# Late squares, residual stores by tile, and a feed-forward norm whose roots are taken on tokens

### What does this kernel compute?

```python
x_mid = x + gt_a * (concat([y_ret, y_mla]) @ w_out)
x = x_mid + gt_f * sq_relu_mlp(modulate(rms_norm(x_mid, g_ffn), sh_f, sc_f), w_ff1, w_ff2)
return rms_norm(x, g_final)            # end of the first block

h_res = concat([meta, x])              # 16 + 1024 tokens
for li in range(2):                    # second block
    h = rms_norm_2(h_res, norm_gain[li])
    f_in, q, k, v, gate = split(h @ w_in[li])
    ...                                # Fourier mixing, rotary, differential attention
    h_res = h_res + y @ w_out[li]
# rms_norm: x * rsqrt(mean(x * x) + eps) * g;  modulate(h, shift, scale) = h * (1 + scale) + shift
```

### Which lines change?

The norm ahead of the feed-forward takes its sums with the squares as the stationary operand and two columns of ones, so they land by token on 128 partitions by 8. Root and reciprocal act on those 8 columns. The result is multiplied into identity matrices, and a product with the matrix of ones spreads it into two PSUM banks, where the scaling reads it. The last square isn't accumulated but summed as a second operand. The shift is added inside the rounding and again inside the rest; the kept tile is shifted later. Ahead of both input projections the squares of the last tile (in the first also two more of another kind) move into the projection's first tiles, with sums at steps 4, 6 and 7 of 8 and all roots after the tiles. The next weights are split earlier, some into buffers of their own. The residual ahead of the second layer is stored tile by tile and waited for in the next phase. The scaling of the residual in the first layer goes by halves of the tokens. In the rotary part of the head norms, loads and arithmetic come one weight tile later.

```diff
--- before.py
+++ after.py
@@ -814,14 +807,37 @@
     def open_tiles(self):
         self.s_hi, self.s_lo, self.s_lsum, self.s_lroot, self.s_lrec, self.s_turned, self.s_rc, self.s_e = self.sems(
             "hi", "lo", "late_sum", "late_root", "late_reciprocal", "root_turned", "root_copied", "eps")
+        self.s_lsq, self.s_lacc, self.s_lxsq, self.s_lxacc = self.sems("late_sq", "late_acc", "late_x_sq", "late_x_acc")
         self.n = KD
-        self.sum_turns = {0: (0, 1), 2: (2,), 3: (3,), 5: (4,)}
-        self.root_turns = {2: (0, 1), 3: (2,), 4: (3,), 6: (4,)}
+        self.sum_turns = {4: (0, 1), 6: (2, 3), 7: (4,)}
+    def square_at(self, act, m, s, first):
+        if not (isinstance(m, int) and m == KD - 1):
+            super().square_at(act, m, s, first)
+    def accumulate_at(self, dve, m, s, first):
+        if not (isinstance(m, int) and m == KD - 1):
+            super().accumulate_at(dve, m, s, first)
+    def squares_act(self, act, n):
+        if n == 2:
+            act.activation(self.sq[(KD - 1) % 2][:], self.parts[0]["src"](KD - 1), ACT.Square).then_inc(self.s_lsq, 1)
+    def sums_dve(self, dve, n):
+        if n == 2:
+            dve.wait_ge(self.s_lsq, 1)
+            dve.tensor_tensor(self.acc[0][:], self.acc[0][:], self.sq[(KD - 1) % 2][:], ALU.add).then_inc(self.s_lacc, 1)
+    def wait_sums(self, pe, j):
+        if j == 0:
+            pe.wait_ge(self.s_lacc, 1)
     def sums_at(self, pe, q):
         jobs = self.jobs()
         for j in self.sum_turns.get(q, ()):
             if j < len(jobs):
+                self.wait_sums(pe, j)
                 if j >= 2:
                     pe.wait_ge(self.s_lroot, j - 1)
...
@@ -836,11 +852,10 @@
             for cols, gain in self.spans(n):
                 last = act.activation(p["out"](n)[0][:, cols], p["src"](n)[:, cols], ACT.Copy, scale=gain)
             last.then_inc(self.s_hi, 1)
-            for j in self.root_turns.get(n, ()):
-                if j < len(jobs):
-                    _, dst, eps = jobs[j]
-                    act.wait_ge(self.s_lsum, j + 1)
-                    act.activation(dst, self.k.ps[:, 6 + j % 2, 0:dst.shape[-1]], ACT.Sqrt, bias=eps, scale=1.0 / DM).then_inc(self.s_lroot, 1)
+            self.squares_act(act, n)
+        for j, (_, dst, eps) in enumerate(jobs):
+            act.wait_ge(self.s_lsum, j + 1)
+            act.activation(dst, self.k.ps[:, 6 + j % 2, 0:dst.shape[-1]], ACT.Sqrt, bias=eps, scale=1.0 / DM).then_inc(self.s_lroot, 1)
     def tiles_dve(self, dve):
         p = self.parts[0]
...
@@ -960,16 +977,44 @@
             dve.wait_ge(self.s_accx, m)
             dve.tensor_tensor(self.rx[:], self.rx[:], self.sq_x[m % 2][:], ALU.add).then_inc(self.s_accx, 1)
-    def split_hi(self, act, s, raw, wh):
+    def split_hi(self, act, s, raw):
         act.wait_ge(self.s_w[s], 16)
-        act.activation(wh[:, s, :], raw[:, s, :], ACT.Copy).then_inc(self.s_whi, 1)
-    def split_lo(self, dve, s, raw, wh, wl):
+        act.activation(self.first[0][s], raw[:, s, :], ACT.Copy).then_inc(self.s_whi, 1)
+    def split_lo(self, dve, s, raw):
         dve.wait_ge(self.s_whi, 2 - s)
-        dve.tensor_tensor(wl[:, s, :], raw[:, s, :], wh[:, s, :].bitcast(F32), ALU.subtract).then_inc(self.s_wlo, 1)
+        dve.tensor_tensor(self.first[1][s], raw[:, s, :], self.first[0][s].bitcast(F32), ALU.subtract).then_inc(self.s_wlo, 1)
     def spans(self, n):
         return [(slice(0, META), self.parts[0]["gain"](n)), (slice(META, L2), self.both[:, n:n + 1])]
+    def squares_act(self, act, n):
+        last, res = KD - 1, self.k.res
+        if n == 2:
+            act.activation(self.sq_join[last % 2][:, 0:META], res[:, last, 0:META], ACT.Square)
+            act.activation(self.sq_join[last % 2][:, META:], self.x(last), ACT.Square, scale=self.root[:, last:last + 1]).then_inc(self.s_lsq, 1)
+        if n in (3, 4):
+            m = n + 3
+            act.activation(self.sq_x[m % 2][:], self.x(m), ACT.Square).then_inc(self.s_lxsq, 1)
+    def sums_dve(self, dve, n):
+        if n in (2, 3):
+            if n == 3:
+                dve.wait_ge(self.s_lsq, 1)
+                dve.wait_ge(self.s_lacc, 1)
+            dve.tensor_tensor(self.R[:], self.R[:], self.sq_join[n % 2][:], ALU.add).then_inc(self.s_lacc, 1)
+        if n == 4:
+            dve.wait_ge(self.s_lxsq, 1)
+            dve.tensor_tensor(self.rx[:], self.rx[:], self.sq_x[0][:], ALU.add).then_inc(self.s_lxacc, 1)
+    def wait_sums(self, pe, j):
+        if j == 0:
+            pe.wait_ge(self.s_lacc, 2)
+        if j == 3:
+            pe.wait_ge(self.s_lxacc, 1)
+            pe.wait_ge(self.s_lxsq, 2)
     def jobs(self):
...
@@ -991,25 +1036,31 @@
     def dve(self, dve, m):
         norm = self.norm
-        if m == 1:
-            dve.wait_ge(norm.s_lroot, 3 + len(norm.cx))
-            for a, w in norm.cx:
-                dve.reciprocal(norm.rx[:, a:a + w], norm.rx[:, a:a + w]).then_inc(self.s_r, 1)
-        if m == 2:
-            dve.wait_ge(self.s_r, len(norm.cx))
+        if m in (1, 2):
+            c, (a, w) = m - 1, norm.cx[m - 1]
+            dve.wait_ge(norm.s_lroot, 3 + m)
+            dve.reciprocal(norm.rx[:, a:a + w], norm.rx[:, a:a + w]).then_inc(self.s_r, 1)
+        if m in (2, 3):
+            a, w = norm.cx[m - 2]
+            dve.wait_ge(self.s_r, m - 1)
             for q in range(KD):
-                dve.scalar_tensor_tensor(out=norm.x(q), in0=norm.x(q), scalar=norm.k.vec[:, V_GFIN + q:V_GFIN + q + 1],
-                                         in1=norm.rx[:], op0=ALU.mult, op1=ALU.mult).then_inc(self.s_scaled, 1)
+                x = norm.x(q)[:, a:a + w]
+                dve.scalar_tensor_tensor(out=x, in0=x, scalar=norm.k.vec[:, V_GFIN + q:V_GFIN + q + 1],
+                                         in1=norm.rx[:, a:a + w], op0=ALU.mult, op1=ALU.mult).then_inc(self.s_scaled, 1)
     def sp_last(self, sp):
         for q in range(KD):
-            sp.wait_ge(self.s_scaled, q + 1)
+            sp.wait_ge(self.s_scaled, KD + q + 1)
             sp.dma_start(self.spill[:, q, :], self.norm.k.res[:, q, :]).then_inc(self.s_kept, 16)
         sp.wait_ge(self.s_kept, 16 * KD)
+def per_slot(t):
+    return [t[:, s, :] for s in (0, 1)]
 def gemm(nc, k, name, w_rows, MT, KT, xh, xl, chunks, evac_act=None, evac_dve=None, preloaded=False, then=None, load=None, norm=None,
-         follow=None, store_tile=None, side=None, first_raw=None, ahead=None, split_first=None, split_next=False, chunks_at=None, late=None):
+         follow=None, store_tile=None, side=None, first_raw=None, ahead=None, split_first=None, split_next=None, chunks_at=None, late=None, stored=None):
...
@@ -1088,23 +1142,22 @@
                 if side:
                     side.sp_first(sp)
                 loop(sp, body)
+                if split_next is not None:
+                    for s in slots:
+                        sp.wait_ge(w_lo[s], NI)
+                        sp.dma_start(n_raw[:, s, :], n_rows(s)).then_inc(n_in[s], 16)
                 if store_tile:
                     store(NI - 1)
-                    sp.wait_ge(s_stored, MT * 16)
-                if split_next:
-                    for s in slots:
-                        sp.wait_ge(w_lo[s], NI)
-                        sp.dma_start(n_raw[:, s, :], n_rows(s)).then_inc(n_in[s], 16)
-                elif then:
+                    if not stored:
+                        sp.wait_ge(s_stored, MT * 16)
+                if split_next is None and then:
                     for s in slots:
                         sp.wait_ge(w_lo[s], NI)
                     fetch_first(sp, k, then)
                 if side:
                     side.sp_last(sp)
-                if follow:
-                    follow.keep(sp)
             @block.scalar
             def _(act):
...
@@ -1129,6 +1182,10 @@
                             side.act(act, i * 2 + s)
                         act.wait_ge(done[s], i + 1)
+                        if split_next is not None and last and s not in own:
+                            act.wait_ge(n_in[s], 16)
+                            act.activation(nh[s], n_raw[:, s, :], ACT.Copy).then_inc(n_hi[s], 1)
                         if evac_act:
                             evac_act(act, i * 2 + s, s, i, bank(i * 2 + s, s), freed[s], first)
                         if follow:
...
@@ -1137,13 +1194,12 @@
                             follow.square_at(act, i * 2 + s, s, first)
                         if not last:
                             hi(s, i + 1, False)
+                        if split_next is not None and last and s == 0:
+                            for x in own:
+                                act.wait_ge(n_in[x], 16)
+                                act.activation(nh[x], n_raw[:, x, :], ACT.Copy).then_inc(n_hi[x], 1)
                 loop(act, body)
-                if split_next:
-                    for s in slots:
-                        act.wait_ge(n_in[s], 16)
```

(154 more changed lines are left out.)

20 lines of the change are left out of this document (8 added, 12 removed).

### What did one profiled run look like?

The page is one execution under the profiler, slowest core; times in us unless marked ns, Lnnn a source line. Parts: engine busy times, 40 slices in busy tenths (PEclk is TensorE's granted clock), DMA queues, the critical chain, the costliest instruction groups (busy, mean ns, idle before and its releaser), DMA issues. The chain is left out here.

```text
span 2850.8 us, 35833 instructions
## 1 busy us (share of the span) xinstructions
PE 2650.0 (93%) x14397; PEld 2271.8 (80%) x14397; DVE 1441.8 (51%) x2011; ACT 1054.3 (37%) x1846; POOL 455.5 (16%) x283
## 2 busy tenths in 40 slices
PE   6999868999979999999989999999997999989899
PEld 2877666998767888888879999778897998678887
DVE  5743672434367666666667222257633522336652
ACT  4312453444153333343352222267622222136640
POOL 0012201432000000000000000069700000008740
PEclk8999989999989999999999999999998999999999
DMA  5541101001211111111112132323022114133212
GB/s 229 187 138 39 30 16 56 1 1 51 68 41 42 60 52 37 60 60 45 44 55 104 49 76 63 89 57 74 10 105 107 45 41 103 28 104 80 46 74 89
DMA packets 66562, 189.46 MB, mean 66 GB/s; under 512 B 7904, under 2 KB 26720, under 8 KB 65376
## 3 DMA queue, kind: packets, MB, share of 16 engines
q1 hardware_dynamic: 66400, 187.22, 21.7%
HBM read 146.79 MB, written 16.97 MB: 57 GB/s over the span
## 5 line engine op out<-in xcount | busy, mean ns | idle before, releaser
L2528 DVE SCALAR_TENSOR_TENSOR res<-ps,gates,res 128x1024 f32<-128x1024 f32 x120 | 148.6, 1279 | 100.0 <-PE ps L2658 100.0
L1843 DVE TENSOR_REDUCE da_negmax<-ps 128x1 f32<-128x1040 f32 x136 | 168.0, 1237 | 34.4 <-PE ps L1697 27.8
L2382 ACT ACTIVATE wo_wh<-ff_raw 128x512 fp32r<-128x512 f32 x120 | 75.3, 628 | 281.8 <-DVE ff_raw L2497 114.2
L1828 POOL TENSOR_TENSOR da_E<-da_E,da_F 128x1040 f32<-128x1040 f32 x68 | 163.8, 2409 | 5.7
L1740 PE MATMUL ps<-da_aT,v 128*128 128x128 f32 (+1 forms) x1224 | 159.2, 276 | 0.7 <-ACT qk L1800 0.7
L2658 PE MATMUL ps<-ff_h_hi,wo_wh 128*128 128x512 f32 x512 | 157.8, 389 | 1.4 <-DVE res L2528 1.3
L2658 PE MATMUL ps<-ff_h_lo,wo_wh 128*128 128x512 f32 x512 | 157.6, 389 | 0.0
L2658 PE MATMUL ps<-ff_h_hi,wo_wl 128*128 128x512 f32 x512 | 157.6, 389 | 0.0
L1740 PEld LDWEIGHTS ps<-da_aT,v 128*128 128x128 f32 x1224 | 152.1, 197 | 1.1 <-ACT qk L1800 1.1
L1826 POOL TENSOR_SCALAR da_F<-da_F,da_mixed 128x1040 f32<-128x1040 f32 x68 | 77.4, 1138 | 460.2 <-DVE da_mixed L1854 459.6
L861 POOL MEMSET h_hi<- 128x112 f32 x2 | 0.4, 194 | 902.0 <-POOLq L65 902.0
(11 more groups left out here) (519 smaller groups left out, 6539.4 us busy)
## 6 DMA issues: line engine op xcount, KB each, us to landing
ff_raw<-w_ff SPq DMA_DIRECT2D x48, 512.0 KB, 3.5
ada_w<-w_ada SPq DMA_DIRECT2D x16, 1024.0 KB, 7.6
ff_raw<-w_in SPq DMA_DIRECT2D x20, 512.0 KB, 3.7
pf_raw<-w_in SPq DMA_DIRECT2D x20, 512.0 KB, 3.6
wo_raw<-w_out SPq DMA_DIRECT2D x18, 512.0 KB, 4.6
st_q<-st_q_rounded SPq DMA_DIRECT2D x32, 260.0 KB, 5.0
ada_w<-w_ada SPq DMA_DIRECT2D x4, 2048.0 KB, 16.9
ff_down_raw<-w_ff SPq DMA_DIRECT2D x16, 512.0 KB, 3.5
```

The lines of the kernel that those rows point to most:

```text
L1828: pool.tensor_tensor(e, e, f, ALU.add).then_inc(s_A, 1)
L1843: dve.tensor_reduce(nm[:, n % 4:n % 4 + 1], window(n), AX.X, ALU.max, negate=True).then_inc(s_nm, 1)
L2382: act.activation(ring(wh, i), src, ACT.Copy).then_inc(s_hi, 1)
L2528: last = dve.scalar_tensor_tensor(out=res[:, m, :], in0=k.ps[:, b:b + 2, :].rearrange("p c w -> p (c w)"), scalar=gate[:, m:m + 1], in1=re ...
```

### How fast was the old version?

| what | us |
|---|---|
| time, median of 3 runs | 2854.81 (2846.01 to 2857.57) |
| the profiled execution: its time / its span | 2852.61 / 2850.8 |
| TensorE busy (matmul) | 2650.0, 93% of the span |
| VectorE, ScalarE busy | 1441.8 (51%), 1054.3 (37%) |
| granted TensorE clock, mean | 0.964 of full speed |
| sums of the norm ahead of the feed-forward, TensorE x4 | 3.78 |
| scale, shift, rounding, rest of one tile of it | 1.28, 1.15, 1.06, 1.23 |
| one input tile of the first input projection: ScalarE, VectorE | 0.29 + 1.13, 0.24 + 1.28 |
| the same tile on TensorE: six groups of three matmuls | groups start 0.475 apart, 2.85 in all |

### What was predicted before the run?

TensorE was taken to bound nearly all of the kernel, except at three joints; 6 + 5.3 + 12.3 = 23.6 us saved gave 2831 us, between 2821 and 2841.

### Faster or slower?

Faster: a run takes 1.3% less time than it did.

The changed kernel takes 2817.76 us (median of 6, 2813.16 to 2819.44) against 2854.51 us; the ratio is 0.9873, with a 95% interval of 0.9858 to 0.9887. On another chip the same pair gave 2820.19 us against 2849.4 us, 0.9898 (0.9876 to 0.9919).

What follows compares the result with a forecast made beforehand.

Steps and rivals of the forecast that it cites:

- right joints: Three places where one phase hands the residual to the next: feed-forward's norm, first and second input projections; together 23.6 us.
- The later rotary stage I count as zero.: Head norms' rotary part in the input projections: moving its loads and arithmetic later was counted as zero gain.
- Squares and additions that hide behind the products: Both input projections: a tile costs ScalarE and VectorE 1.1 to 1.5 us each, TensorE 2.85, so moved work hides.
- 0.5 us lost to late sums in the first projection: First input projection: sums that now stand among the products cost 0.5 us, taken off the 5.8 us saved.
- The strongest way to the other side: Both projections: late roots and halved scaling hold first evacuations, row stores delay weight loads; 12 us each, about 2856 us.
- The norm ahead of the feed-forward, 6 us: Feed-forward's norm: small sums, tiny root and reciprocal, one exposed spread product; phase closes near 804, shift leaves first tile's chain; 6 us.
- Into the first projection, 5.8 us: End of feed-forward: squares, additions and splits move elsewhere, one 1.28 us update is left, phase ends near 1483.7; saves about 5.8 us.
- Into the second projection, 12.3 us: Ahead of the second layer: stores by tile, not waited for, start the phase near 2177.5; 12.8 us less 0.5.

### Why was the prediction wrong: right joints, but the rotary move put at zero?

**The main cause.** The forecast was 23.6 us, for 2831 us; the kernel gained 29 to 37. The gain is time in which TensorE stood idle or ran at the lower clock: 12.7 us at the start of the second layer, mostly the store of the residual that is no longer waited for there, which was forecast, and 10 to 14 us that were not. These 10 to 14 us, the largest piece that was missed, come from a weight tile that SyncE issued too late. In each layer's input projection the rotary part of the head norms put two table loads and a wait for an exchange of rows into SyncE's queue ahead of the next 512 KB weight load. In the kernel before it was issued 12.9 us after two stores of rows, landed late, and ScalarE waited 7.17 us for it; TensorE then stood for 3.6 us (4.2 in the second layer) and worked behind that at a granted clock of 0.86 over 25 us (1.2 GHz for a part of them, 2.4 GHz for the rest). With the weight load put first in the queue and nothing else changed in the kernel before, the two stretches from the Fourier products to the value products, one in each layer, went from 250.7 and 299.2 us to 243.7 and 292.1 us; with the old order and the old place of VectorE's rotary arithmetic put back in the changed kernel they were 251.1 and 299.3. Two more traces of the kernel before had 248.0 and 298.4, and 247.8 and 298.7 us. So it is worth 10 to 14 us by these stretches. By medians it is less, 7.5 us, from 2847.25 to 2839.75 us (0.9969, interval 0.9958 to 0.998), and 9 to 10 us for the putting back, and the difference isn't explained.

**"The later rotary stage I count as zero."** This is the step that failed: the prediction gave no reason for the zero, and the runs show 10 to 14 us. TensorE's waits for the head norm's squares, 7.7 us in two places, stood in the trace of the kernel before, and were not followed back to the DMA.

**Squares and additions that hide behind the products, and 0.5 us lost to late sums in the first projection.** The additions did hide, but the term was mis-sized with the wrong sign. Up to the first Fourier product the first projection went from 65.9 to 62.4 us. Before, ScalarE took roots between its tiles and so waited for TensorE's sums; the last tile, the three reciprocals behind it and the first evacuation came late, and TensorE stood 3.07 us. With the roots after the tiles no tile waits for a sum. Putting four roots back between the tiles made the stretch 67.8 us, with a wait of 4.21 us. Scaling the residual by halves is not the reason: with it whole again the stretch was 62.3 us. The strongest way to the other side, that late roots and halved scaling hold evacuations, was thus the opposite of what happened. The late sums do cost time all the same: the roots alone are worth 5.4 us (67.8 to 62.4), and the stretch gained 3.5. The 1.9 us between them are what the second projection's stretch lost, where the working is given below; for the first one this is an argument and not shown.

**The norm ahead of the feed-forward, 6 us.** The mechanism was right and the size too large: 3.05 us (19.15 to 16.10 from product to product); with the old norm put back in the changed kernel it was 18.1, which makes 2 us. The forecast had about 2 us for the small sums and one exposed product for the spread, and so the norm's end 7.9 us after TensorE's last product; it came after 11.3. The sums after the last square took 3.57 us and the spread 3.78 us, both at a granted clock of 0.50, that is 1.2 GHz. The old sums took 3.78 us at 0.50 in one trace and 2.8 us in four others. In two runs the small sums kept 1.00 and took 1.95 us, and from product to product it was 14.5 us: even there the gain, 4.4 to 4.7 us, is under the forecast. The Trainium skill, "TensorE: Matmul & The Clock Gate", section "What's actually happening", says that the clock is gated by recent activity and that the moment of a change varies from run to run; these traces agree, with the same instructions after the same 0.91 us gap at either level.

**Into the first projection, 5.8 us.** Right: from the first feed-forward product to the phase start went from 675.3 to 669.1 us, 6.2. (By the prediction's own times, 1489.78 and 1483.7, the phase's end moves 6.1 us, and not 5.8.)

**Into the second projection, 12.3 us.** Right in mechanism and nearly in size. The phase start came 3.2 us after TensorE's last product in place of 15.2, that is 12 us. The stretch ahead of the phase start went from 381.4 to 366.8 us (means) and the one behind it from 58.3 to 60.2, which leaves 12.7. The 1.9 us given back are two things. In both kernels the first tile reaches TensorE 2.7 us after the phase's start. Before, the first two sums ran in that gap; now they stand among the products (at 2174.04 in its trace), where they and the slower group behind them take 1.2 us, which the forecast had at 0.5. And the first products now meet the low clock, three matmuls in 1.07 us in place of 0.63, which is the other 0.7 us. With the residual stored whole again, and the wait for it inside the phase, the kernel took 14.5 us more than the changed kernel beside it, 11.0 of them as TensorE's wait for the first tile.

The terms as measured: 3 + 6.2 + 3.5 + 12.7 + 10 to 14 for the queue give 35 to 39 us. The last stretch, which the change doesn't touch, was 2.2 us longer (303.3 to 305.5); 1.5 of them are TensorE's waits for the transfer of `st_low`, 12.9 us in the profiled kernel before and 14.4 in the changed one. What makes that transfer later, and why the stretches ahead of the norm vary by some us from run to run, is open. By the medians the gain is 37 us on one chip and 29 on another, and which of the two sizes is typical is open too.

### What carries over to other kernels?

List every wait of the bottleneck engine in the stages that a change touches, and follow each back to the transfer or the queue that ended it, before a term is called zero. In a queue that issues in order, put loads that feed the bottleneck ahead of tables, exchanges and waits. Keep an engine that produces tiles from waiting for the engine that consumes them: take roots after all tiles.

### What did the runs show of the hardware that was not expected?

A DMA issue can hold SyncE's queue for long: the first table behind the two row stores took 4.17 us to issue and the second 4.46, and when a weight load stood in the table's place it took the same 4.17 us, and 4.46 again for what stood next. So the time goes with the place behind the row stores and not with the transfer that is issued; why is open.

The wait for the late weight tile was 7.17, 6.17 and 5.86 us in three executions of the same program, so a cost that hangs on a transfer is a range: the 14 us that two pairs of traces gave are its upper end, and two others gave 10 to 11.

The same matmuls with two columns each ran at a granted clock of 0.50 or 1.00 in runs with the same instructions ahead of them: sixteen took 3.57 us in four traces and 1.95 us in two.
